# Summing the expert rows of a mixture-of-experts layer by adding scatters in DRAM

## The chip, the cores and the metric

The kernel runs on one core of a Trainium2 chip. The metric is the time of one execution on the device in microseconds (us). Five engines work side by side: TensorE (PE, with its weight loads shown as PEld), VectorE (DVE), ScalarE (ACT), GpSimd (POOL) and SyncE (SP). Each takes its own instructions in order, they wait for each other through semaphores, and 16 DMA engines move the data.

## The reference

The reference is one layer of a decoder: projections, three kinds of attention, a merge, a first layer norm, and then a mixture of experts with a second layer norm. The change concerns how the experts' results are summed. There are 512 tokens of 1024 numbers, 64 experts, and each token picks 8 experts, so an expert has 64 tokens on average.

```python
    def expert_block(args):
        tok, wb, e = args
        xb = x_pad[tok]
        h = jax.nn.silu(xb @ w_gate[e]) * (xb @ w_up[e])
        return (h @ w_down[e]) * wb[:, None].astype(xb.dtype)
...
    y = jnp.zeros((T + 1, D), x.dtype).at[buf_tok].add(yb.reshape(P, D))[:T]
    shared = (jax.nn.silu(xt @ sh_gate) * (xt @ sh_up)) @ sh_down
```

The layer ends in `x = LN(alpha*x + ffn)`, where `ffn` is the routed sum, the shared expert and a gated embedding term.

## The kernel before

After the first norm, `x1` (512 rows) stands in SBUF and in a DRAM copy `x1_dram`. The tile `acc` (four pieces of 128 rows, `acc[:, i, :]`) collects `alpha*x1`, the embedding term and the shared expert. Router code on VectorE works out which tokens an expert has. From its tables come, for each expert, a column of token numbers (`IDX`) and a column of places for its results (`IDY`).

The 64 experts run one after another in a loop of four turns per pass. With `n` the number of the expert, one turn does this on each engine:

- SP loads the weights: 2 MB of gate and up weights for expert n+4 once expert n has used its buffer (`load_gate_up`), and 1 MB of down weights (`load_down`).
- POOL issues `gather(n+4)`, an indirect DMA that fetches the tokens' rows from `x1_dram`, and `scatter(n)`, an indirect DMA that writes the expert's rows to DRAM. A row is 4 KB. Rows of unused places are skipped through the bounds check.
- PE multiplies by gate and up (`up`, 24 matmuls), turns the next expert's rows (`rows_turn`), turns the hidden values (`hidden_turn`) and multiplies by down (`down`, 8 matmuls).
- ACT copies weights (`weights_upper`, line 982) and writes the scaled result into one of two `y` buffers (`y_evac`, line 1016).
- DVE does the other half of the weights (`weights_lower`, line 1331), the hidden values, and `rows_of(n)` (line 1473), which puts the expert's places and weights into the columns that `scatter(n)` and `y_evac(n)` use. `rows_of(n)` first waits until the scatter of expert n-2 has landed, since that one used the same `y` buffer. In VectorE's order `rows_of(n)` stands ahead of `hidden_evac(n)` (line 1494), which `down(n)` needs.

In DRAM, every expert has its own rows in `y_dram` (4096 rows), so that no two scatters touch the same row and none waits for another. At the end each token's eight rows are fetched back: 32 gathers on POOL (`gather_choice`, line 733), of 128 rows each, by a table `dest` that VectorE works out early (lines 1343 to 1364). The gathers of the first choices are mixed with the last four scatters, because choice k can be read once expert 63-k is written. PE adds four of the choices and `acc` in PSUM (line 2007), VectorE adds the other four to `acc` (line 1552), and VectorE then runs the last norm on PSUM, tile by tile (lines 1559 to 1572), while SP stores the finished tiles (line 623).

If an expert has more than 128 tokens, further passes run; that doesn't happen with these inputs, so the branches are skipped.

Of the kernel before, what the change touches and what calls it, by code (L numbers as in the profile page):

```python
# [18 lines left out]
P = 128  # L19
# [16 lines left out]
YROWS = TOPK * T  # L36
PE_CHOICES, DVE_CHOICES = (7, 6, 5), (4, 3, 2, 1)
# [53 lines left out]
def build(nc, A, out):  # L91
    ctx = ExitStack()
    with ctx:
# [100 lines left out]
        def down_w(r):  # L194
# [17 lines left out]
        dest = at(51712, 32).bitcast(U32).rearrange("p (i k) -> p i k", i=NT)  # L212


        rows_at = [[40960 + D * i for i in range(NT)], [28672, 29696, 45056, 46080]]
        rows_at += [[o + D * i for i in range(NT)] for o in
                    (gu_upper_at[1], gu_upper_at[0], gu_at[3], gu_at[2], gu_at[1], gu_at[0])]

        def last_rows(i, k):
            return at(rows_at[k][i], D)  # L220

# [14 lines left out]
        dd = at(11136, 256).rearrange("p (i e) -> p i e", i=NT)  # L236
        d8 = at(11392, 32).rearrange("p (i g) -> p i g", i=NT)
# [4 lines left out]
        before = [at(11968, 64), at(12032, 64)]  # L242
        minus_p = at(12096, 1)
# [9 lines left out]
        slot_row = sm(320, 64)  # L253
# [22 lines left out]
        IDY = small2[:, 0:64]  # L276
# [10 lines left out]
        y_dram = nc.dram_tensor("y_rows", (YROWS, D), F32, kind="Internal").ap()  # L287
# [48 lines left out]
        xg_zero, rows_zero = sem("xg_zero"), sem("rows_zero")  # L336
# [11 lines left out]
        rows_summed, rows_added = sem("rows_summed"), sem("rows_added")  # L348
        choice_in = [None] + [sem(f"choice_in{k}") for k in range(1, TOPK)]
        first_choice_in = [sem(f"first_choice_in{i}") for i in range(NT)]  # L350
# [141 lines left out]
        def _(sp):  # L492
# [99 lines left out]

            def expert_loads(b):
# [34 lines left out]
        def _(pool):  # L628
# [61 lines left out]
            last_row = pool.to_reg(YROWS - 1)  # L690
# [12 lines left out]
            def scatter(b, it, r):  # L703
                n = turn(b, it, r)
                pool.wait_ge(y_out, 2 * n + 2)
                pool.sem_inc(pool_turn, 1)
                pool.indirect_dma_start(  # L707
                    y_dram, bass.IndirectOffsetOnAxis(ap=idyr[0:CAP, r:r + 1], axis=0),
                    y[0:CAP, r % 2, :], None,
                    bounds_check=last_row, oob_is_err=False).then_inc(scattered[r % 2], 16)  # L710

            def rows_but_the_last(b):
                for r in range(NR):
                    gather(b, 0, r)
                with pool.Fori(0, NEXP // NR - 1) as it:
# [3 lines left out]

            def rows_landed(b, e):  # L720

                for s in range(2):
                    pool.wait_ge(scattered[s], 16 * (NEXP // 2 * b + (e - s) // 2 + 1))

            def expert_rows(b):
# [3 lines left out]
                rows_landed(b, NEXP - 1)  # L729

            def gather_choice(k):
                for i in range(NT):
                    pool.indirect_dma_start(
                        last_rows(i, k), None, y_dram,
                        bass.IndirectOffsetOnAxis(ap=dest[:, i, k:k + 1], axis=0),
                        bounds_check=last_row, oob_is_err=False).then_inc(choice_in[k] if k else first_choice_in[i], 16)

# [1311 lines left out]
```

## Time and profile before

| What | us |
|---|---|
| Median of 3 runs (1456.93 to 1460.96) | 1458.73 |
| The profiled execution | 1451.18 |
| Its span in the trace | 1449.5 |
| PE busy (95% of the span) | 1379.2 |
| DVE busy (61%) | 890.8 |
| ACT busy (47%) | 682.9 |
| POOL busy (22%) | 325.3 |

The profiled execution is 7.55 us faster than the median. All times within the kernel below count from the start of the span of that one execution. The expert loop fills the span from about 740 to 1390 us, and what follows it is the tail.

### The profile page before, as it was taken

The page shows a single profiled execution, that of the slowest core. Times are in us where ns is not written, and L with a number is a line of the kernel's source. Part 1 is how long each engine was busy: PE and PEld are TensorE (multiplying, and loading weights), DVE is VectorE, ACT ScalarE, POOL GpSimd, SP SyncE. Part 2 cuts the span into 40 slices and gives each one's busy share as a digit, 9 for nine tenths or more (in the row PEclk, how much of TensorE's full clock was granted, in tenths as well). Part 3 has the DMA queues.
Part 4 walks back from the last instruction along what each step waited for, and adds up shares of the span by engine and source line. Part 5 has one row for each costly group of instructions (what it writes and reads, how often), then busy time and mean ns, then how long its engine had stood idle before and what let it go on. Part 6 is the DMA issues. An engine that isn't in the chain of part 4 may idle for free.

```text
span 1449.5 us, 18805 instructions
## 1 busy us (share of the span) xinstructions
PE 1379.2 (95%) x6453; PEld 967.3 (67%) x6453; DVE 890.8 (61%) x1670; ACT 682.9 (47%) x1043; POOL 325.3 (22%) x204
## 2 busy tenths in 40 slices
PE   6999999999997998999989999999999999999984
PEld 5778777567775587744457777677776767767631
DVE  3243465555565476468857677676766767667646
ACT  4343454455565351210045665656556565565510
POOL 1000000000000000000114344443444434444570
PEclk9999999999999999999999999999999999999996
DMA  9521121222203635522359999999999999999792
GB/s 313 172 78 59 59 77 49 87 80 87 88 30 78 213 117 211 178 98 113 149 184 343 376 359 372 356 370 368 364 369 359 360 366 348 373 357 363 281 367 116
DMA packets 106608, 329.25 MB, mean 227 GB/s; under 512 B 17904, under 2 KB 57392, under 8 KB 81968
## 3 DMA queue, kind: packets, MB, share of 16 engines
q1 hardware_dynamic: 79568, 269.37, 49.5%
q0 software_dynamic: 25472, 58.76, 11.9%
q8 instruction: 35, 0.57, 0.2%
q10 hardware_dynamic: 1504, 0.30, 0.1%
q14 instruction: 29, 0.24, 0.0%
HBM read 317.89 MB, written 44.04 MB: 250 GB/s over the span
## 4 chain that ended last, share of the span: by engine, by line
PE 85%; DVE 6%; ACT 3%; DMA 2%; issue 2%; POOL 1%; ACTq 0%; POOLq 0%; SPq 0%; DVEq 0%
PE bank L1962 15%; PE bank L1940 8%; PE bank L1938 8%; PE bank L1939 8%; PE bank L1597 7%; PE bank L1599 7%; PE bank L1598 7%; PE bank L1856 4%; PE bank L1873 4%; PE bank L1668 3%; PE bank L1687 2%; PE bank L1704 2%; PE bank L1759 2%; PE bank L1884 2%; PE bank L1908 1%
## 5 line engine op out<-in xcount | busy, mean ns | idle before, releaser
L1331 DVE TENSOR_TENSOR halves<-floats,halves 128x4096 fp32r<-128x4096 f32 x64 | 283.2, 4425 | 152.5 <-ACT halves L982 152.5
L707 POOL DMA_INDIRECT y_rows<-floats,small x64 | 204.9, 3201 | 339.7 <-ACT floats L1016 311.3
L1938 PE MATMUL bank<-halves,halves 128*128 128x512 f32 x512 | 231.7, 453 | 3.1 <-DVE halves L1434 1.7
L1962 PE MATMUL bank<-floats,floats 128*128 128x512 f32 x512 | 230.5, 593 | 2.4 <-DVE floats L1494 2.4
L982 ACT ACTIVATE halves<-floats 128x4096 fp32r<-128x4096 f32 x64 | 231.7, 3621 | 0.0
L1597 PE MATMUL bank<-halves,halves 128*128 128x512 f32 (+3 forms) x552 | 207.5, 376 | 4.0 <-DVE halves L1086 1.7
L1599 PE MATMUL bank<-halves,halves 128*128 128x512 f32 (+3 forms) x552 | 202.7, 367 | 0.0
L1598 PE MATMUL bank<-halves,halves 128*128 128x512 f32 (+3 forms) x552 | 202.6, 367 | 0.0
L1940 PE MATMUL bank<-halves,halves 128*128 128x512 f32 x512 | 201.5, 394 | 0.0
L1939 PE MATMUL bank<-halves,halves 128*128 128x512 f32 x512 | 199.9, 390 | 0.0
L1962 PEld LDWEIGHTS bank<-floats,floats 128*128 128x128 f32 x512 | 92.5, 190 | 94.7 <-issue 91.8
L1009 ACT ACTIVATE floats<-bank 128x256 f32<-128x256 f32 x64 | 24.6, 385 | 257.7 <-PE bank L1940 257.7
L876 ACT ACTIVATE floats<-floats,small 128x128 f32<-128x128 f32 (+6 forms) x160 | 77.1, 484 | 95.4 <-DVE small L1143 87.8
L1938 PEld LDWEIGHTS bank<-halves,halves 128*128 128x128 f32 x512 | 96.9, 189 | 35.0 <-issue 14.8
L1597 PEld LDWEIGHTS bank<-halves,halves 128*128 128x128 f32 x552 | 104.9, 190 | 21.5 <-issue 4.1
L1939 PEld LDWEIGHTS bank<-halves,halves 128*128 128x128 f32 x512 | 96.6, 189 | 31.1 <-issue 14.8
L1599 PEld LDWEIGHTS bank<-halves,halves 128*128 128x128 f32 x552 | 104.7, 190 | 17.5
L1136 DVE SCALAR_TENSOR_TENSOR floats<-floats,bank 128x256 f32<-128x256 f32 (+4 forms) x160 | 54.3, 398 | 100.4 <-PE bank L1668 100.4
L1598 PEld LDWEIGHTS bank<-halves,halves 128*128 128x128 f32 x552 | 104.9, 190 | 15.9 <-issue 0.2
L1940 PEld LDWEIGHTS bank<-halves,halves 128*128 128x128 f32 x512 | 96.1, 188 | 22.1
L667 POOL DMA_DIRECT2D gate_rows<-floats x16 | 9.0, 562 | 373.3 <-ACT floats L837 373.3
L1078 DVE TENSOR_TENSOR halves<-floats,halves 128x2048 fp32r<-128x2048 f32 (+1 forms) x26 | 59.7, 2295 | 47.4 <-ACT halves L789 47.0
(255 smaller groups left out, 1894.7 us busy)
## 6 DMA issues: line engine op xcount, KB each, us to landing
floats<-in_exp_w_gate_dram SPq DMA_DIRECT2D x64, 1024.0 KB, 5.2
floats<-in_exp_w_up_dram SPq DMA_DIRECT2D x64, 1024.0 KB, 7.9
floats<-in_exp_w_down_dram SPq DMA_DIRECT2D x64, 1024.0 KB
floats<-in_w_in_dram SPq DMA_DIRECT2D x24, 1024.0 KB, 5.3
floats<-in_nsa_w_k_dram SPq DMA_DIRECT2D x4, 1024.0 KB, 13.1
floats<-in_nsa_w_v_dram SPq DMA_DIRECT2D x4, 1024.0 KB, 10.2
gate_rows<-floats POOLq DMA_DIRECT2D x16, 256.0 KB, 3.7
floats<-gate_rows SPq DMA_DIRECT2D x4, 1024.0 KB, 24.1
```

What stands on the lines that cost most here:

```text
L707: pool.indirect_dma_start(y_dram, bass.IndirectOffsetOnAxis(ap=idyr[0:CAP, r:r + 1], axis=0), y[0:CAP, r % 2, :], None, bounds_check=last_ ...
L876: last = act.activation(row, row, ACT.Exp, bias=negm[:, s % 2, j:j + 1], accum_out=esum[:, s % 2, j:j + 1])
L982: act.activation(gu_upper(r), gu_raw(r), ACT.Copy).then_inc(e_upper, 1)
L1078: dve.tensor_tensor(lower(n, w), chunk(n, w), upper(n, w), ALU.subtract).then_inc(lower_ready, 1)
L1331: dve.tensor_tensor(gu_lower(r), gu_raw(r), gu_upper(r), ALU.subtract).then_inc(e_lower, 1)
L1597: mm(dst, sh(k), mh(k), start=(k == 0), stop=False)
L1598: mm(dst, sh(k), ml(k), start=False, stop=False)
L1599: last = mm(dst, sl(k), mh(k), start=False, stop=(k == tiles - 1))
L1938: mm(dst, xgh[:, r % 2, k, :], wh[:, :, k, :], start=(k == 0), stop=False)
L1939: mm(dst, xgh[:, r % 2, k, :], wl[:, :, k, :], start=False, stop=False)
L1940: last = mm(dst, xgl[:, r % 2, k, :], wh[:, :, k, :], start=False, stop=(k == ND - 1))
L1962: last = mm(bank[5 + half][:, :], hT[:, r % 2, k, :], dn[:, k, 512 * half:512 * half + 512], start=(k == 0), stop=(k == NF - 1))
```

## The change

The experts' rows no longer have places of their own. A DRAM tensor `sum_dram` of 512 rows holds one sum per token. SP stores `acc` there once the shared expert is in it (2 MB, semaphore `acc_stored`), and every expert's scatter adds its rows to the rows of its tokens (`compute_op=ALU.add`), by the token column `IDX`. Two experts can share a token, so a scatter first waits until the one before it has landed. After the last scatter POOL tells SP (`experts_done`), SP loads the sums back into `acc` in four DMAs of 512 KB, and VectorE runs the last norm on `acc` in SBUF. Gone are the zero fill of the end of `y_dram`, the tables `slot_row`, `dest` and `IDY`, the 32 gathers of the tail, and the additions on PE and VectorE.

```diff
@@ SP
+            sp.wait_ge(sh_used, NT)
+            sp.dma_start(sum_dram.rearrange("(i p) d -> p i d", p=P), acc).then_inc(acc_stored, 16)
...
+            sp.wait_ge(experts_done, 1)
+            for i in range(NT):
+                sp.dma_start(acc[:, i, :], sum_dram[i * P:(i + 1) * P, :]).then_inc(total_in[i], 16)
@@ POOL
-            for r in range(NR):
-                pool.dma_start(y_dram[YROWS - CAP * (NR - r):YROWS - CAP * (NR - r - 1), :],
-                               xg[0:CAP, r, :]).then_inc(rows_zero, 16)
-            pool.wait_ge(rows_zero, 16 * NR)
...
                 pool.wait_ge(y_out, 2 * n + 2)
+                if r % 2:
+                    pool.wait_ge(scattered[0], 16 * (second(b, it, r) + 1))
+                elif not (isinstance(n, int) and n == 0):
+                    pool.wait_ge(scattered[1], 16 * second(b, it, r))
                 pool.sem_inc(pool_turn, 1)
                 pool.indirect_dma_start(
-                    y_dram, bass.IndirectOffsetOnAxis(ap=idyr[0:CAP, r:r + 1], axis=0),
-                    y[0:CAP, r % 2, :], None,
-                    bounds_check=last_row, oob_is_err=False).then_inc(scattered[r % 2], 16)
+                    sum_dram, bass.IndirectOffsetOnAxis(ap=idyr[0:CAP, r:r + 1], axis=0),
+                    y[0:CAP, r % 2, :], None, compute_op=ALU.add,
+                    bounds_check=last_token, oob_is_err=False).then_inc(scattered[r % 2], 16)
...
+                if b == 0:
+                    pool.wait_ge(acc_stored, 16)
...
-                for r, choices in enumerate(([(7, 61)], [(6, 62)], [(5, 63)], [(4, 64), (3, 63)])):
-                    for k, ups in choices:
-                        pool.wait_ge(gu_done, ups)
-                        rows_landed(0, NEXP - 1 - k)
-                        gather_choice(k)
-                    scatter(0, NEXP // NR - 1, r)
-                pool.wait_ge(gu_done, NEXP)
-                for k in (2, 1, 0):
-                    rows_landed(0, NEXP - 1 - k)
-                    gather_choice(k)
-                pool.nop()
+            pool.sem_inc(experts_done, 1)
@@ DVE
-            count = bank[7][:, 256:320]
-            link(dve.tensor_copy(before[0], count))
...
-                dve.tensor_scalar(IDY, IDX, float(T), 65536.0, ALU.is_ge, ALU.mult).then_inc(index_chain, 1)
...
-                dve.tensor_copy(idyr[:, r:r + 1], IDY[:, bass.ds(e, 1)])
+                dve.tensor_copy(idyr[:, r:r + 1], IDX[:, bass.ds(e, 1)])
...
-            for k in DVE_CHOICES:
-                dve.wait_ge(choice_in[k], 16 * NT)
...
+            for i in range(NT):
+                dve.wait_ge(total_in[i], 16)
                 for c in range(2):
-                    last = dve.bn_stats(stats[:, c, :], total[c])
+                    last = dve.bn_stats(stats[:, c, :], acc[:, i, 512 * c:512 * c + 512])
@@ PE
-            for k in PE_CHOICES:
-                pe.wait_ge(choice_in[k], 16 * NT)
...
-                add_to_total(i, last_rows(i, 0), stop=True).then_inc(rows_summed, 1)
```

On POOL, one turn of the expert loop before. `floats_40960_4096` holds the gathered rows and `floats_30720_2048` the two `y` buffers:

```order
L694 REGISTER_ALU
L696 ISA [waits col_ready]
L698 DMA floats_40960_4096<-x1_rows,small 128x1024 [waits xgt_done]
L705 ISA
L707 DMA y_rows<-floats_30720_2048,small 4096x1024 [waits y_out]
```

The scatter waits for its own rows alone. The same turn on POOL now:

```order
L674 REGISTER_ALU
L676 ISA [waits col_ready]
L678 DMA floats_40960_4096<-x1_rows,small 128x1024 [waits xgt_done]
L686 ISA
L688 ISA [waits y_out]
L692 DMA sum_rows<-floats_30720_2048,small 512x1024 [waits scattered0]
```

The scatter has a second wait, for the scatter of the expert before. On SP, the place between the loads of the last norm's gains and the loop's weight loads, before:

```order
L586 DMA floats_45056_2048<-in_sh_w_down_dram 128x2x1024 [waits ple_done]
L591 DMA floats_38912_2048<-in_ln2_g_dram 128x1024 [waits sh_gu]
L591 DMA floats_38912_2048<-in_ln2_b_dram 128x1024
L566 DMA floats_12288_4096<-in_exp_w_gate_dram 128x2048 [waits gu_done]
L566 DMA floats_12288_4096<-in_exp_w_up_dram 128x2048
```

The weight loads followed at once. The same place on SP now, where `floats_32768_4096` is `acc`:

```order
L570 DMA floats_38912_2048<-in_ln2_g_dram 128x1024 [waits sh_gu]
L570 DMA floats_38912_2048<-in_ln2_b_dram 128x1024
L573 DMA sum_rows<-floats_32768_4096 128x4x1024 [waits sh_used]
L545 DMA floats_12288_4096<-in_exp_w_gate_dram 128x2048 [waits gu_done]
L545 DMA floats_12288_4096<-in_exp_w_up_dram 128x2048
```

The store of `acc` stands ahead of the weight loads, behind a wait of its own. On VectorE, the start of the last norm before:

```order
L1552 TENSOR_TENSOR floats_4096<-floats_4096,floats_1024 128x1024 [waits choice_in1,final_chain]
L1552 TENSOR_TENSOR floats_4096<-floats_4096,floats_1024 128x1024 [waits final_chain] x3
L1559 BN_STATS small<-bank 128x6 [waits final_chain,rows_summed]
L1559 BN_STATS small<-bank 128x6
L1561 BN_AGGR small<-small 128x2 [waits final_chain]
```

The norm waited for sums in PSUM. The same place on VectorE now:

```order
L1466 UNCONDITIONAL_BRANCH
L1487 BN_STATS small<-floats_4096 128x6 [waits total_in0]
L1487 BN_STATS small<-floats_4096 128x6
L1489 BN_AGGR small<-small 128x2 [waits final_chain]
L1490 TENSOR_SCALAR small<-small 128x1 [waits final_chain]
```

It waits for the first of the four loads.

## Rows read from the trace of the kernel before

**Rows 1.** The page's busy time of each engine, with share and instructions.

```profile
PE 1379.2 (95%) x6453; PEld 967.3 (67%) x6453; DVE 890.8 (61%) x1670; ACT 682.9 (47%) x1043; POOL 325.3 (22%) x204
```

**Rows 2.** Busy time by stretch of the expert loop, DMA share and GB/s last.

```profile
core 0: us, PE busy (x) PEld busy (x) DVE busy (x) ACT busy (x) POOL busy (x), PEclk, DMA share, GB/s
780.00:820.00 40.00, 40.00 (x168) 28.35 (x168) 27.94 (x36) 24.24 (x25) 17.48 (x8) 1.00 0.96 372
980.00:1140.00 160.00, 160.00 (x670) 113.82 (x669) 111.08 (x143) 96.84 (x97) 69.92 (x32) 1.00 0.93 365
```

**Rows 3.** Timeline of one turn: start, duration, engine, line, what, idle before.

```profile
903.35 3.36 POOL L707 DMA_INDIRECT y_rows<-floats,small  x1 [5.40 <-ACT floats L1016]
...
906.56 0.33 SPq L566 DMA_DIRECT2D floats<-in_exp_w_gate_dram  x1
...
907.02 1.01 POOL L698 DMA_INDIRECT floats<-x_rows,small  x1 [0.30 <-issue]
...
911.34 1.27 ACT L1016 ACTIVATE floats<-bank,small 128x512 f32<-128x512 f32 x2
...
911.49 4.42 DVE L1331 TENSOR_TENSOR halves<-floats,halves 128x4096 fp32r<-128x4096 f32 x1 [2.34 <-ACT halves L982]
...
913.43 3.35 POOL L707 DMA_INDIRECT y_rows<-floats,small  x1 [5.40 <-ACT floats L1016]
...
915.83 0.15 DVE L1473 CAST small<-small 128x1 uint32 x1
...
917.17 3.60 PE L1962 MATMUL bank<-floats,floats 128*128 128x512 f32 x8
```

**Rows 4.** The scatters' line from 900 to 1300 us: durations in ns, landing.

```profile
L707 POOL DMA_INDIRECT y_rows<-floats,small x40: 2907/3356/3360, 903.4 to 1296.2; - x40
...
DMA to landing us min/median/max: 4.7/6.6/7.6
```

**Rows 5.** The gathers' line in the same stretch.

```profile
L698 POOL DMA_INDIRECT floats<-x_rows,small x40: 1012/1014/1017, 907.0 to 1299.9; - x40
...
DMA to landing us min/median/max: 7.5/8.1/9.2
```

**Rows 6.** The first four gathers, before the loop, 720 to 735 us.

```profile
DMA to landing us min/median/max: 3.6/4.1/7.3
```

**Rows 7.** The 32 gathers of the tail (line 733).

```profile
DMA to landing us min/median/max: 4.4/5.9/9.7
```

**Rows 8.** Timeline of the tail on POOL, ACT, PE, VectorE and SP's queue.

```profile
1385.38 1.00 POOL L707 DMA_INDIRECT y_rows<-floats,small  x1 [2.98 <-DMA y_rows<-floats,small]
...
1389.03 1.27 ACT L1016 ACTIVATE floats<-bank,small 128x512 f32<-128x512 f32 x2 [4.47 <-PE bank L1962]
...
1390.41 20.87 PE L2007 MATMUL bank<-floats,small 128*128 128x512 f32 x48 [1.42 <-issue]
...
1394.24 1.28 ACT L1058 ACT_TABLE_LOAD   x1 [3.95 <-issue]
...
1426.96 1.30 DVE L1559 BATCH_NORM_STATS2 small<-bank 128x6 f32<-128x512 f32 x2 [7.30 <-PE bank L2007]
...
1431.92 14.84 SPq L623 DMA_DIRECT2D out_dram<-floats  x4
```

**Rows 9.** The four stores of the result (line 623).

```profile
DMA to landing us min/median/max: 2.6/2.6/2.6
```

**Rows 10.** Timeline before the loop on VectorE, POOL and SP's queue.

```profile
649.79 0.23 DVE L1344 COPY floats<-bank 128x64 f32<-128x64 f32 x1
...
657.18 0.69 DVE L1323 TENSOR_TENSOR floats<-floats,bank 128x512 f32<-128x512 f32 x1 [1.36 <-ACT floats L988]
...
725.48 1.07 POOL L698 DMA_INDIRECT floats<-x_rows,small  x1 [32.94 <-DVE small L1421]
...
738.74 1.28 DVE L1460 TENSOR_TENSOR floats<-floats,bank 128x512 f32<-128x512 f32 x2 [2.60 <-PE bank L1908]
...
745.87 0.33 SPq L566 DMA_DIRECT2D floats<-in_exp_w_gate_dram  x1
```

More of the change, by code:

```diff
@@ L347, in build @@
                              "ht_out", "y_done", "y_out"))
-        rows_summed, rows_added = sem("rows_summed"), sem("rows_added")
-        choice_in = [None] + [sem(f"choice_in{k}") for k in range(1, TOPK)]
-        first_choice_in = [sem(f"first_choice_in{i}") for i in range(NT)]
+        acc_stored = sem("acc_stored")
+        total_in = [sem(f"total_in{i}") for i in range(NT)]
         out_ready, stored = sem("out_ready"), sem("stored")
@@ L714, in rows_but_the_last @@
                     gather(b, 0, r)
-                with pool.Fori(0, NEXP // NR - 1) as it:
+                if b == 0:
+                    pool.wait_ge(acc_stored, 16)
+                for r in range(NR):
+                    gather(b, 1, r)
+                    scatter(b, 0, r)
+                with pool.Fori(1, NEXP // NR - 1) as it:
                     for r in range(NR):
@@ L728, in expert_rows @@
                     scatter(b, NEXP // NR - 1, r)
[L729 to L736, printed above, removed]
-            rows_but_the_last(0)
+                for s in range(2):
+                    pool.wait_ge(scattered[s], 16 * (NEXP // 2) * (b + 1))
+            expert_rows(0)
             pool.wait_ge(cnt_ready, 1)
@@ L741, in _ @@
             with pool.If(most > CAP):
-                for r in range(NR):
-                    scatter(0, NEXP // NR - 1, r)
-                rows_landed(0, NEXP - 1)
                 expert_rows(1)
@@ L1566, in _ @@
                     dve.wait_ge(ln2_in, 32)
-                for c in range(2):
-                    cols = slice(512 * c, 512 * c + 512)
-                    last = dve.scalar_tensor_tensor(acc[:, i, cols], total[c], mv[:, 0:1], ln2[:, 0, cols],
-                                                    ALU.subtract, ALU.mult)
-                flink(last)
+                flink(dve.scalar_tensor_tensor(acc[:, i, :], acc[:, i, :], mv[:, 0:1], ln2[:, 0, :],
+                                               ALU.subtract, ALU.mult))
                 dve.scalar_tensor_tensor(acc[:, i, :], acc[:, i, :], rstd, ln2[:, 1, :],
@@ L2003, in _ @@
                 pe.nop()
-            def add_to_total(i, rows, start=False, stop=False):
-                for half in range(2):
-                    last = mm(bank[2 * i + half][:, :], ident, rows[:, 512 * half:512 * half + 512],
-                              start=start, stop=stop)
-                return last
-            for k in PE_CHOICES:
-                pe.wait_ge(choice_in[k], 16 * NT)
-                for i in range(NT):
-                    if k == PE_CHOICES[0] and i == 2:
-                        pe.wait_ge(y_out, 2 * turn(0, NEXP // NR - 1, NR - 1) + 2)
-                    add_to_total(i, last_rows(i, k), start=k == PE_CHOICES[0])
-            for i in range(NT):
-                pe.wait_ge(rows_added, i + 1)
-                add_to_total(i, acc[:, i, :])
-            for i in range(NT):
-                pe.wait_ge(first_choice_in[i], 16)
-                add_to_total(i, last_rows(i, 0), stop=True).then_inc(rows_summed, 1)
 _INS = ["x", "p", "w_in", "nsa_pe_k", "nsa_w1_k", "nsa_w2_k", "nsa_pe_v", "nsa_w1_v", "nsa_w2_v", "swa_sinks",
```

63 lines of the change are left out of this document (6 added, 57 removed).

## The prediction

> **What bounds the kernel now.** I read the page's busy times first [rows 1]: PE is busy for 95% of the span. The table by stretch [rows 2] shows where it has no slack: between 780 and 1300 us PE is busy for the whole of every stretch, at a granted clock of 1.00, and the DMA share is 0.93 to 0.96 at the same time, with 365 to 372 GB/s. So the expert loop has two nearly full resources, and PE is the one that sets the pace. From one scatter's issue to the next it is 913.43 - 903.35 = 10.08 us [rows 3]; that is one expert. The tail is bound differently. PE's last expert ends when ACT takes its result at 1389.03; the last norm starts at 1426.96 and the last store is issued at 1431.92 + 14.84 = 1446.8 [rows 8]. The 38 us between 1389 and 1427 are gathers on POOL and the additions that wait for them.
>
> **What goes from the front of the loop.** VectorE's tables lie between 649.79 and 655.8, some 6 us, but there VectorE falls idle: it waits 1.36 us for ACT until 657.18 [rows 10], and that wait only gets longer. POOL's zero fill goes too, and POOL idled 32.94 us before its first gather [rows 10]. I cost both at 0. The new 2 MB store on SP waits for the shared expert, whose last addition ends at 738.74 + 1.28 = 740.0, while SP's next weight load was issued only at 745.87 [rows 10]: nothing is held behind it. Its landing is needed by the first scatter at about 762; ahead of that it holds gather 4 on POOL, whose rows PE wants some 30 us later. Cost 0; without that cover it would be the store's landing, up to some 10 us once.
>
> **The wait in the loop.** This term decides the sign. Before, scatter n waited only for its own rows. Now POOL can issue it only when scatter n-1 has landed, and the gather behind it on POOL waits too. The chain from one scatter to the next has three links:
>
> - POOL's reaction: ACT's result ends at 911.34 + 1.27 = 912.61 and the scatter's row starts at 913.43, so 0.82 us.
> - The issue itself. It lasts 3.36 us in the rows, but only because VectorE's long weight instruction (911.49 to 915.91) runs beside it: the scatter row ends 0.87 us after that, at 916.78 [rows 3]. In the tail, with no such instruction beside it, a scatter takes 1.00 us [rows 8]. A scatter that is released late misses that instruction, so I take 1.0.
> - The landing after the issue has ended, which I call L.
>
> A chain of 0.82 + 1.0 + L is longer than 10.08 if L is over 8.26 us. VectorE has nearly the same limit: `rows_of(n)`, at 915.83, waits for the scatter that was issued at 903.35, and behind it in its queue stands the hidden copy that PE's `down` at 917.17 needs [rows 3]; that scatter's issue ended at 906.71, so L over 9.1 stops VectorE, and then PE.
>
> What L is for an adding scatter the trace doesn't show. From below: a plain scatter lands at a median of 6.6 us from its start, or 6.6 - 3.36 = 3.2 after its end (1.3 to 4.2) [rows 4]. An adding one moves the same rows and reads the sums besides, so it isn't shorter. From above: reading the sums is what the gather does, the same number of rows of 4 KB from DRAM beside the same weight loads (SP issues 2 MB at 906.56, the gather follows at 907.02 [rows 3]), and it lands at 8.1 - 1.0 = 7.1 us after its end [rows 5]. Read first and then written, the adding scatter needs 7.1 + 3.2 = 10.3, or 7.1 + 4.2 = 11.3 with the slowest scatter.
>
> I take a value near the gather's end, since the reading has to be done and meets the same loads. Rows that arrive early can be written while others are read, so of the write I count the middle between the fastest and the median scatter, (1.3 + 3.2) / 2 = 2.25. L = 7.1 + 2.25 = 9.35, the chain is 11.2, and an expert takes 11.2 - 10.1 = 1.1 us more. That holds for experts 2 to 59, while weights still stream: 58 x 1.1 = 64 us longer. With a write of 1.3 the chain is 10.2 and the loop 58 x 0.14 = 8 us longer; with 4.2 it is 13.1 and 176 us; with L at 3.2 it is 0.
>
> The Trainium skill, DMA: Bandwidth & Descriptors, section Anatomy of one DMA — SWDGE (gpsimd) path, gives a fit for one such DMA of about 2.0 us plus its bytes over 436 GB/s. By it an estimate for 64 rows read and written, 0.5 MB, is 3.2 us; the loop would hide that, and the sum would be the tail's gain alone. The trace disagrees where it can: the gather moves 0.26 MB and takes 7.1 us, so under this stream the rows decide.
>
> **The tail.** The 32 gathers, the additions and their waits go. In their place: the scatter of expert 62 is issued at 1385.38 and its issue ends at 1386.4, as before. Now that the weight stream is over, reading is cheaper: 4.1 - 1.0 = 3.1 us for the gathers ahead of the loop [rows 6], 5.9 - 1.0 = 4.9 for those of the tail, which queue behind each other [rows 7]. With 1.3 to 2.25 for the write L is 4.4 to 7.2; I take 5.5, so it lands at 1391.9. ACT's last result is there at 1390.3. The last scatter follows 0.8 us later, takes 1.0 and lands 5.5 after that, at 1399.2. POOL then reads the count and passes the branches: on PE the same step took 1.42 us, on ACT up to 3.95 [rows 8]; I take 2, to 1401.2. SP loads the sums. A store of that size lands after 2.6 us [rows 9], a tail gather of it after 4.4 to 5.9 [rows 7]; 4.5 gives 1405.7. The other three loads arrive while VectorE works, since it needs (14.84 - 0.33) / 3 = 4.84 us a tile, by the distance of the stores [rows 8]. The norm's instructions stay, with an operand in SBUF instead of PSUM; I cost that at 0. The norm starts 1427.0 - 1405.7 = 21.3 us sooner. With all terms at their ends this is 13 to 28.
>
> **Sum.** Loop +64, tail -21, front 0: 43 us longer. On the execution's own 1451.18 us that is 1494; the median of the runs is 1458.73, 7.55 higher, so I forecast 1501. The own range of this case, a chain that PE can't hide, is 1463 to 1590: from L = 8.7, where the loop loses 26, to L = 10.9, where it loses some 153.
>
> **The rivals.**
>
> - **The loop hides the wait** (faster). If the reads of a scatter's rows overlap well, L stays under 8.26. For it: the fastest scatter needs 1.3 us, so between that and the limit there are 7 us for reading, and the gather's 7.1 may itself be mostly time spent behind the 2 MB of weights, which a scatter at another phase avoids. Against it: the read is added to the write, and 7.1 + 1.3 is over the limit already. It gives 1458.7 - 21.3 = 1437, down to 1431 with the shortest tail.
> - **The rows of a scatter wait for each other** (slower still). 64 rows over 16 engines are 4 each. If an engine finishes a row before it starts the next, four trips of 3.1 us [rows 6] are L = 12.4, the chain 14.2, and the loop 58 x 4.1 = 240 us longer: 1678. For it: nothing in this trace adds in DRAM. Against it: a whole gather of 64 rows takes 3.1 us there, so plain rows do overlap. The Trainium skill (DMA: Bandwidth & Descriptors, section Two DMAs through the same engine are not ordered) tells of two read-modify-write packets of one row on one queue, of which the second mostly read stale data if it followed directly; so an engine starts the next one before the first is written. That speaks against this rival too, and no run here shows it yet.
> - **The DMA engines become the bound** (no change). Per expert 365 GB/s x 10.08 us = 3.68 MB are moved; the sums' reads add 0.26. At 376 GB/s, a little above the 372 of [rows 2], 3.94 MB take 10.5 us, or 58 x 0.4 = 23 us in all, which the tail gives back: 1460.
>
> **How the numbers follow.** The chances go by L. Under 8.26: 0.35, at 1437. From there to 8.7, or the DMA bound: 0.03 still faster, 0.06 no change. From 8.7 to 10.9, the forecast: 0.42. Above, the third case included: 0.14. A measurement of this kernel tells about 0.3% (4.4 us) from no change. So faster 0.38, same 0.06, slower 0.56. The range of 8 in 10 runs from 1433, which leaves out the best tails, to 1590, which leaves out L over 10.9.
>
> **What would show each step.** In the loop, the idle time ahead of POOL's scatter should end with the scatter before instead of ACT, the scatters should be about 11.2 us apart, and VectorE's row for the next places should show idle time that a DMA ended; PE should no longer be busy all of a stretch, and the DMA rate fall to about 3.94 MB / 11.2 us = 350 GB/s. If instead the scatters stay 10.08 us apart and still wait for ACT, the first rival holds. Landing from the start should be about 10.4 us. In the tail, the norm should begin about 15 us after ACT's last result instead of 37. The forecast is wrong if the landing is under 9.3 us from the scatter's start where the issue takes 1.0, or if adding makes the issue on POOL longer, which I have at 1.0.

## The result and the profile after

The changed kernel takes 1480.22 us (median of 4 runs, 1469.49 to 1482.5), the kernel before, run beside it, 1458.37 us. The ratio is 1.0148 with a 95% interval of 1.011 to 1.0185: slower by some 22 us. The forecast was 1501, slower. The profiled execution took 1481.47 us with a span of 1479.7, so it lies 30.2 us of span above the profiled execution of before. These two executions stand 8.4 us further apart than the medians: the one of before was 7.2 us below its median, the one of after 1.2 us above.

The busy times of the changed kernel, as in [rows 1], and a stretch of the expert loop, as in [rows 2]:

```profile
PE 1361.2 (92%) x6372; PEld 961.0 (65%) x6372; DVE 872.1 (59%) x1619; ACT 685.9 (46%) x1043; POOL 204.5 (14%) x168
```

```profile
980.00:1140.00 160.00, 151.78 (x617) 106.14 (x616) 104.84 (x130) 90.64 (x87) 38.01 (x30) 1.00 0.97 339
```

PE is no longer busy for all of the stretch: it idles 8 of 160 us, at the same granted clock of 1.00, and the DMA engines move 339 GB/s instead of 365.

The adding scatters' line from 900 to 1300 us, which answers to [rows 4]: durations in ns, what ended POOL's idle time before them, who waited for them, and the time from start to landing:

```profile
L692 POOL DMA_INDIRECT sum_rows<-floats,small x37: 1572/1572/3546, 903.7 to 1295.9; - x37
its engine sat idle before it (us, times) until:
  PE bank L1796: 151.8, 19
  DMA sum_rows<-floats,small: 134.1, 17
...
who waited for it (us, times):
...
  DVE small L1408: 62.1, 34
...
DMA to landing us min/median/max: 7.7/10.2/11.8
```

37 scatters lie between 903.7 and 1295.9, so one follows the other after 392.2 / 36 = 10.89 us, where it was 392.8 / 39 = 10.07 before. The idle time that the view puts down to PE (line 1796) belongs to the landing as well: a scatter waits only for ACT's products and for the scatter before, and with the products ready for some 5 us the landing was last, 0.8 us ahead of it. L, the landing after the issue's end, is 10.2 - 1.57 = 8.6 us.

One turn, as in [rows 3]:

```profile
966.36 0.33 SPq L545 DMA_DIRECT2D floats<-in_exp_w_gate_dram  x1
...
966.77 0.15 DVE L1408 CAST small<-small 128x1 uint32 x1 [1.14 <-DMA sum_rows<-floats,small]
...
967.44 1.57 POOL L692 DMA_INDIRECT sum_rows<-floats,small  x1 [8.69 <-PE bank L1796]
967.50 0.42 DVE L1429 COPY floats<-bank 128x256 f32<-128x256 f32 x1 [0.44 <-issue]
...
968.17 3.70 PE L1885 MATMUL bank<-floats,floats 128*128 128x512 f32 x8 [1.11 <-DVE floats L1429]
...
978.22 0.15 DVE L1408 CAST small<-small 128x1 uint32 x1 [2.52 <-DMA sum_rows<-floats,small]
...
978.89 1.57 POOL L692 DMA_INDIRECT sum_rows<-floats,small  x1 [8.54 <-DMA sum_rows<-floats,small]
...
979.14 3.24 PE L1885 MATMUL bank<-floats,floats 128*128 128x512 f32 x7 [0.63 <-DVE floats L1429]
```

One landing, at about 966.6, releases three engines: VectorE's `rows_of` (line 1408), behind it the hidden copy (line 1429) for which PE's `down` (line 1885) waits, and 0.8 us after the landing POOL's next scatter. PE therefore stops 1.11 us here and 0.63 us there.

The tail, as in [rows 8]:

```profile
1442.84 1.26 ACT L978 ACTIVATE floats<-bank,small 128x512 f32<-128x512 f32 x2 [3.85 <-PE bank L1885]
1445.86 1.53 POOL L692 DMA_INDIRECT sum_rows<-floats,small  x1 [4.54 <-DMA sum_rows<-floats,small]
1454.40 1.76 SPq L606 DMA_DIRECT2D floats<-sum_rows  x4
1457.70 1.29 DVE L1487 BATCH_NORM_STATS2 small<-floats 128x6 f32<-128x512 f32 x2 [19.32 <-DMA floats<-sum_rows]
```

And the scatter of turn 59 in the kernel before and, below it, in the changed one:

```profile
1356.65 3.35 POOL L707 DMA_INDIRECT y_rows<-floats,small  x1 [5.40 <-ACT floats L1016]
```

```profile
1411.16 3.85 POOL L692 DMA_INDIRECT sum_rows<-floats,small  x1 [3.81 <-ACT floats L978]
```

With the first scatters at 761.72 before and 766.06 after (both shown further down), the 30.2 us of span divide so:

| Stretch | before | after | difference |
|---|---|---|---|
| start to scatter 0 | 761.7 | 766.1 | +4.3 |
| scatter 0 to scatter 59 | 594.9 | 645.1 | +50.2 |
| scatter 59 to the end of ACT's last result | 33.7 | 32.9 | -0.7 |
| ACT's last result to the norm | 36.7 | 13.6 | -23.1 |
| norm to the end | 22.5 | 22.0 | -0.5 |

The first line isn't the change's. Between 600 and 620 us, ahead of anything that it touches, PE's granted clock was 0.91 before and 0.66 after (last three columns: clock, DMA share, GB/s):

```profile
600.00:620.00 20.00, 17.95 (x97) 13.82 (x98) 10.00 (x69) 8.91 (x13) 2.12 (x3) 0.91 0.98 347
```

```profile
600.00:620.00 20.00, 19.31 (x89) 16.89 (x90) 5.84 (x41) 7.53 (x11) 2.11 (x3) 0.66 0.73 245
```

The lower of the clock's two levels (0.50) held from about 600 to 612 us after and for some 4 us before, both times right behind a stop of PE. SP's loads ahead of it came 1.4 us earlier than before (602.87 against 604.28), those behind it 3.4 us later (616.39 against 612.98). In the experiments below the first scatter starts anywhere from 755.4 to 770.8 us, whatever they change. The wait costs 50 us in the loop and the tail gives 23 back; without the first line 25.9 us are left, near the 21.9 of the medians.

### The profile page after: what moved, and what is told of

Its sections match the earlier page's. It is cut to its first block and busy times, and to the rows that moved or that the text cites. A ratio compares the mean times of both kernels' runs of the same rounds, so it can differ in the third digit from the quotient of the medians.

```text
span 1479.7 us, 18575 instructions
## 1 busy us (share of the span) xinstructions
PE 1361.2 (92%) x6372; PEld 961.0 (65%) x6372; DVE 872.1 (59%) x1619; ACT 685.9 (46%) x1043; POOL 204.5 (14%) x168
## 5 line engine op out<-in xcount | busy, mean ns | idle before, releaser
L1885 PE MATMUL bank<-floats,floats 128*128 128x512 f32 x512 | 237.7, 608 | 37.4 <-DVE floats L1429 35.6
L692 POOL DMA_INDIRECT sum_rows<-floats,small x64 | 113.7, 1777 | 496.1 <-DMA sum_rows<-floats,small 247.4
L978 ACT ACTIVATE floats<-bank,small 128x512 f32<-128x512 f32 x128 | 81.1, 689 | 32.5 <-PE bank L1885 32.0
## 6 DMA issues: line engine op xcount, KB each, us to landing
floats<-in_exp_w_up_dram SPq DMA_DIRECT2D x64, 1024.0 KB, 10.1
```

Of the source, the lines that this page charges most:

```text
L692: pool.indirect_dma_start(sum_dram, bass.IndirectOffsetOnAxis(ap=idyr[0:CAP, r:r + 1], axis=0), y[0:CAP, r % 2, :], None, compute_op=ALU.a ...
L978: act.activation(y[:, r % 2, 512 * half:512 * half + 512], bank[5 + half][:, :], ACT.Copy, scale=wgr[:, r:r + 1]).then_inc(y_out, 1)
L1885: last = mm(bank[5 + half][:, :], hT[:, r % 2, k, :], dn[:, k, 512 * half:512 * half + 512], start=(k == 0), stop=(k == NF - 1))
```

## The experiments

### Is it the adding, or the wait?

All experiments change the kernel after. First the adding alone is taken away, the wait stays. The rows then overwrite the sums, so the output isn't the sum:

```diff
-                    y[0:CAP, r % 2, :], None, compute_op=ALU.add,
+                    y[0:CAP, r % 2, :], None,
```

> The changed kernel with plain scatters: each still waits for the one before, but writes its rows over the sums instead of adding them (so the output is not the sum). Theory (the chain through the landing of an adding scatter sets the loop's pace): a plain scatter issues in about 1.0 us and lands about 3.2 us after that, so the chain 0.8 + 1.0 + 3.2 = 5.0 us hides in PE's 10.08 us; first to last scatter falls from 645 to about 595 us, the whole to about 1480 - 50 = 1430 us. Rival (it is the waiting in series on POOL, with the gather behind the scatter, whatever the DMA does): the loop stays at about 10.9 us an expert, 1480 us. Rival (the added 2 MB store, loads and the rest of the front cost the time): no change either.

1430.31 us, ratio to before 0.979 (0.974 to 0.983). The scatters of 900 to 1300 us:

```profile
L692 POOL DMA_INDIRECT sum_rows<-floats,small x40: 2819/3263/3337, 901.6 to 1294.7; - x40
...
DMA to landing us min/median/max: 5.0/6.4/8.4
```

They are 393.1 / 39 = 10.08 us apart, and land 6.4 - 3.26 = 3.1 us after the issue. So the waiting as such costs nothing, and the tail alone is worth some 26 us. Only the landing of an adding scatter makes the wait long.

Then the wait alone is taken away; the same rows are added, to two tensors in turn:

```diff
-                if r % 2:
-                    pool.wait_ge(scattered[0], 16 * (second(b, it, r) + 1))
-                elif not (isinstance(n, int) and n == 0):
-                    pool.wait_ge(scattered[1], 16 * second(b, it, r))
...
-                    sum_dram, bass.IndirectOffsetOnAxis(ap=idyr[0:CAP, r:r + 1], axis=0),
+                    sums[r % 2], bass.IndirectOffsetOnAxis(ap=idyr[0:CAP, r:r + 1], axis=0),
...
-                dve.wait_ge(total_in[i], 16)
+                dve.wait_ge(total_in[i], 32)
+                flink(dve.tensor_tensor(acc[:, i, :], acc[:, i, :], xg[:, i, :], ALU.add))
```

> The adding scatters stay, but the even experts add to one tensor and the odd ones to another (zeroed before the loop), and no scatter waits for the one before it, only for the last but one through its buffer; at the end both tensors are loaded and VectorE adds them (4 additions of about 1.25 us, one of them ahead of the first norm). The same rows are read, added and written by the DMA engines. Theory (the chain in series): two landings of 8.6 us now share two periods, the loop is back at about 10.1 us an expert, about 595 us first to last scatter, the whole 1430 to 1445 us. Rival (the DMA engines are the bound, or adding rows slows the weight stream): the loop stays at 10.5 to 10.9 us an expert, the whole 1465 to 1485 us.

1439.14 us, 0.986 (0.983 to 0.989). The adding scatters now land 12.1 us from their start, longer than PE's turn, but PE hardly minds: it waits 1.0 us in all for VectorE between 820 and 1300 us, and the scatters are 395.2 / 39 = 10.13 us apart. The DMA engines carry all the added rows at PE's pace, which refutes that they are the bound. The next run joins this with the edit after it.

### VectorE's part

`rows_of` is moved behind the hidden copy:

```diff
                     if before is not None:
                         hidden_evac(b, *before)
+                        rows_of(b, *before)
                     hidden_all(b, it, r)
...
-                    rows_of(b, it, r)
```

> The changed kernel, with VectorE's copy of a scatter's places and weights put behind its hidden copy instead of ahead of it, so that the wait for the landing no longer stands ahead of what PE waits for in VectorE's queue. Theory (the chain on POOL sets the pace, VectorE only passes it on): the period stays at 10.8 to 11.0 us, because POOL still waits for the scatter before, and PE's stop only moves to another place; 1475 to 1485 us. Rival (VectorE's stall is what stops PE, and POOL's chain has room): the period falls to about 10.1 us, about 1430 to 1440 us.

1458.87 us, 1.0015 (0.998 to 1.0045): some 20 us better than the changed kernel. Neither expectation holds. PE still stops, now for the instruction of VectorE behind `rows_of` (line 1369), 14.3 us in all from 780 to 1385 us. Every scatter still waits for the one before, but the distance is 388.5 / 37 = 10.50 us, since L has fallen to 9.6 - 1.57 = 8.0:

```profile
L692 POOL DMA_INDIRECT sum_rows<-floats,small x38: 1572/1572/1573, 902.8 to 1291.3; - x38
...
  DMA sum_rows<-floats,small: 260.7, 36
...
DMA to landing us min/median/max: 8.9/9.6/10.9
```

So L is no constant of the adding scatter, and the theory of a fixed chain has fallen. Both edits together:

> Both edits: two sums without the wait for the scatter before, and VectorE's copy of places behind its hidden copy. Theory (chain in series): as with two sums alone, 1430 to 1445 us, or a few us better if the landing of the last but one scatter (about 8.6 us after its issue) still reaches VectorE late in some turns. Rival (DMA engines the bound): 1465 to 1485 us.

1433.22 us, 0.982 (0.978 to 0.986). In 980 to 1140 us PE is busy for all 160.00 us. A repeat, with another kernel beside it that shortens the end, is told further down.

Next, VectorE asks only for the landing four turns back, as there are four columns of places, and ACT for the one two turns back:

```diff
-                    dve.wait_ge(scattered[r % 2], 16 * second(b, it, r))
+                    dve.wait_ge(scattered[r % 2], 16 * (second(b, it, r) - 1))
...
                 act.wait_ge(ycol_ready, n + 1)
+                if not (isinstance(n, int) and n < 2):
+                    act.wait_ge(scattered[r % 2], 16 * second(b, it, r))
```

> The changed kernel, with VectorE's copy of the places waiting for the scatter four turns back instead of two (there are four places for it); ACT's copy of the products waits for the scatter two turns back in its stead. Each scatter still waits for the one before. Moving the copy on VectorE has shortened the period from 10.98 to about 10.5 us, with a landing of 8.0 instead of 8.6 us after the issue. Theory (VectorE's wait stops PE at the moment when the landing also frees the next scatter, so that the weight loads, which follow PE, come together with the scatter): without any wait on VectorE the landing is again about 8.0, the period 10.3 to 10.5, 1450 to 1462 us. Rival (it was only the place of the copy, and PE has to stop for as long somewhere): 10.9 us and 1475 to 1485 us. Second rival (VectorE's wait was all there is, POOL's chain would fit): 10.1 us, 1430 to 1440 us.

1452.88 us, 0.999 (0.995 to 1.002), L = 9.3 - 1.57 = 7.7. In one stretch PE no longer stops at all, in the next it does:

```profile
980.00:1140.00 160.00, 160.00 (x668) 113.78 (x667) 110.69 (x142) 96.86 (x95) 92.52 (x32) 1.00 1.01 365
1140.00:1300.00 160.00, 157.67 (x647) 110.43 (x646) 106.97 (x140) 96.48 (x94) 75.61 (x31) 0.99 0.98 352
```

This kernel is called the one with four places below. How such a stop begins shows in the timeline of another one, at 868 us:

```profile
868.58 4.43 DVE L1295 TENSOR_TENSOR halves<-floats,halves 128x4096 fp32r<-128x4096 f32 x1 [2.51 <-ACT halves L944]
...
868.89 5.56 POOL L692 DMA_INDIRECT sum_rows<-floats,small  x1 [5.05 <-DMA sum_rows<-floats,small]
...
885.82 1.54 PE L1798 MATMUL bank<-small,floats 128*128 128x128 f32 x8 [2.20 <-DMA floats<-x_rows,small]
```

At 1032.55 a scatter starts 1.37 us ahead of VectorE's long weight instruction and is issued in 1.57 us; this one has slipped to where it meets that instruction. The issue takes 5.56 us instead of 1.57, the landing comes 13.8 us from the start, and ACT waits 4.11 us for it. PE itself stops 2.20 us, for the rows of the gather that stands behind this scatter on POOL. All four stops of PE between 780 and 1385 us are of this kind.

### What the landing depends on

A third of the weights is left out of the loop; the old down weights are used again, so the output is wrong:

```diff
+                if not isinstance(n, int):
+                    sp.nop().then_inc(wd_in[r % 2], 16)
+                    return
                 sp.dma_start(down_w(r), A["exp_w_down"][0, bass.ds(e, 1)].rearrange(
```

> The changed kernel, but from turn 4 on the experts' down weights are not loaded any more (1 MB of the 3.1 MB of weights an expert; the old ones are used again, so the output is wrong). The adding scatter and all waits stay. Theory (a landing of 8.6 us is a scatter's rows waiting among the weights on the DMA engines): with a third of the stream gone the landing after the issue falls to about 5 to 6.5 us, the chain 0.8 + 1.57 + 6 = 8.4 us is under 10.08, and the loop is back at about 10.1 us an expert, 1425 to 1440 us. Rival (an adding scatter's rows wait for each other, whatever streams beside them): the landing stays at about 8.6 and the loop at 10.9 us an expert, about 1480 us.

1436.00 us, 0.987 (0.981 to 0.993). The loop is back at 394.7 / 39 = 10.12 us a turn, but L is 9.3 - 1.57 = 7.7, not 5 to 6.5. The landing is 0.9 us shorter than in the changed kernel, which is just enough; the size was expected wrongly.

The loads are held back until the scatter's issue is done:

```diff
+                if not isinstance(n, int):
+                    sp.wait_ge(rows_issued, n - NR + 1)
                 for w, name in enumerate(("exp_w_gate", "exp_w_up")):
...
                     bounds_check=last_token, oob_is_err=False).then_inc(scattered[r % 2], 16)
+                pool.sem_inc(rows_issued, 3 if isinstance(n, int) and n == 0 else 1)
```

> The changed kernel, with SP holding the gate and up loads of turn k (2 MB) until the scatter of turn k - 6, the one that is next at that moment, has been issued; in the changed kernel they are issued about 2 us ahead of that. Theory (a scatter lands later the closer it comes behind 2 MB of loads): the landing falls under 8 us, the period to 10.1 to 10.5, 1435 to 1462 us. Rival (only how much the DMA engines carry in a period counts, not the order): the landing stays at 8.4 to 8.8 and the time at 1475 to 1485 us, or a little above, as the loads come later.

1521.98 us, 1.045 (1.038 to 1.052): the opposite of the theory. The 2 MB now start right with the scatter, and it lands 11.4 us from its start, L = 9.8:

```profile
1014.53 1.57 POOL L695 DMA_INDIRECT sum_rows<-floats,small  x1 [7.83 <-DMA sum_rows<-floats,small]
1014.53 0.33 SPq L548 DMA_DIRECT2D floats<-in_exp_w_gate_dram  x1
```

The loads in turn wait for the scatter, so the turn grows to 390.7 / 33 = 11.84 us. In the run before this one the 2 MB also started within 1 us of the scatter, and L was 7.7, so at this place the third of the stream was worth some 2 us. What fits both runs is that a scatter lands the later the more of a load goes out while it is under way.

The gather that follows a scatter is made to wait for ACT's next products. It then starts 4.7 us after the scatter's issue instead of 0.3, and ends 1.5 us ahead of the next scatter (medians from 900 to 1300 us):

```diff
                     for r in range(NR):
+                        pool.wait_ge(y_out, 2 * turn(b, it, r) + 2)
                         gather(b, it + 1, r)
...
                 n = turn(b, it, r)
-                pool.wait_ge(y_out, 2 * n + 2)
```

> The changed kernel, with POOL issuing a turn's gather only when ACT has the products of that turn, about 3.5 us after the scatter before, instead of 0.3 us after it. Theory (the gather's rows, issued right behind the scatter's, take a part of the landing): the landing falls by up to 2 us, the period to 10.1 to 10.5 us, 1435 to 1460 us. Rival (the weights alone make the landing): 8.4 to 8.8 us and 1475 to 1485 us.

1479.05 us, 1.016 (1.010 to 1.023), L = 10.1 - 1.57 = 8.5. That the gather is issued right behind the scatter doesn't make the landing. Its rows now go out just ahead of the next scatter, so that they take nothing from a landing isn't shown.

### What sends the first scatter late

In the changed kernel scatter 0 was released by ACT as before, and still nearly every scatter of the loop came late. Its beginning, on POOL and VectorE:

```profile
763.89 4.43 DVE L1293 TENSOR_TENSOR halves<-floats,halves 128x4096 fp32r<-128x4096 f32 x1 [1.69 <-ACT halves L944]
...
766.06 3.74 POOL L692 DMA_INDIRECT sum_rows<-floats,small  x1 [11.53 <-ACT floats L978]
...
774.79 4.42 DVE L1293 TENSOR_TENSOR halves<-floats,halves 128x4096 fp32r<-128x4096 f32 x1 [2.51 <-ACT halves L944]
...
776.75 3.90 POOL L692 DMA_INDIRECT sum_rows<-floats,small  x1 [5.62 <-ACT floats L978]
...
784.72 1.26 ACT L978 ACTIVATE floats<-bank,small 128x512 f32<-128x512 f32 x2
...
789.88 1.58 POOL L692 DMA_INDIRECT sum_rows<-floats,small  x1 [7.87 <-DMA sum_rows<-floats,small]
...
801.53 0.15 DVE L1408 CAST small<-small 128x1 uint32 x1 [2.07 <-DMA sum_rows<-floats,small]
```

The kernel before starts here with this scatter:

```profile
761.72 3.12 POOL L707 DMA_INDIRECT y_rows<-floats,small  x1 [11.42 <-ACT floats L1016]
```

Scatter 1 of the changed kernel comes in time but is issued beside VectorE's instruction: 3.90 us, and the landing 12.3 us from its start, at 789.1. Scatter 2's rows were ready at 784.72 + 1.26 = 785.98, and it starts 3.9 us after that, where 0.8 would do; VectorE first waits in the turn after, at 801.53.

The same happens twice more in this trace. Scatter 16 has nearly caught up, only 1.2 us behind ACT's products, and meets VectorE's instruction:

```profile
941.06 4.43 DVE L1293 TENSOR_TENSOR halves<-floats,halves 128x4096 fp32r<-128x4096 f32 x1 [2.51 <-ACT halves L944]
...
943.39 3.55 POOL L692 DMA_INDIRECT sum_rows<-floats,small  x1 [5.61 <-DMA sum_rows<-floats,small]
...
955.84 1.57 POOL L692 DMA_INDIRECT sum_rows<-floats,small  x1 [7.57 <-DMA sum_rows<-floats,small]
```

It lands 11.6 us from its start, and the next one is late again; scatter 52, at 1335.52, fares alike (issue 3.73, landing 12.3). So the long issue not only makes the first scatter late, it also throws back those that recover.

A fix should be to cut that instruction (`weights_lower`) in four, tried first together with the four places:

```diff
-                dve.tensor_tensor(gu_lower(r), gu_raw(r), gu_upper(r), ALU.subtract).then_inc(e_lower, 1)
+                for c in range(4):
+                    w = slice(ND * F // 2 * c, ND * F // 2 * (c + 1))
+                    last = dve.tensor_tensor(gu_lower(r)[:, w], gu_raw(r)[:, w], gu_upper(r)[:, w], ALU.subtract)
+                last.then_inc(e_lower, 1)
```

> One sum, each scatter behind the one before, VectorE's copy of the places waiting four turns back; and VectorE's long weight instruction (4.43 us) in four pieces. In the one with four places, PE is busy all of many stretches, but at three scatters in the loop the issue fell beside the long instruction and took up to 5.56 us instead of 1.57, ACT and PE stopped, and 3 x some 5 us went. Theory (the long instruction holds POOL's issue): with pieces an issue beside them takes at most about 2.7 us, the stops go, first to last scatter 597 to 605 instead of 612 us, the whole 1435 to 1446 us. Rival (the pieces follow each other without a gap, POOL gets no turn between them): issue up to 5.5 us as before, 1449 to 1460 us.

1428.75 us, 0.982 (0.978 to 0.986), better than expected. The scatters are 392.9 / 39 = 10.07 us apart, and more of them wait for ACT again (23) than for a landing (14):

```profile
L692 POOL DMA_INDIRECT sum_rows<-floats,small x40: 1572/1782/2459, 902.8 to 1295.7; - x40
its engine sat idle before it (us, times) until:
  ACT floats L980: 150.3, 23
  DMA sum_rows<-floats,small: 92.5, 14
...
DMA to landing us min/median/max: 5.8/7.2/10.1
```

The issue costs 1.78 us beside the four pieces, and L is 7.2 - 1.78 = 5.4. One turn shows where the scatter stands:

```profile
790.11 4.63 DVE L1297 TENSOR_TENSOR halves<-floats,halves 128x1024 fp32r<-128x1024 f32 x4 [2.42 <-ACT halves L944]
...
792.07 1.84 POOL L692 DMA_INDIRECT sum_rows<-floats,small  x1 [6.60 <-ACT floats L980]
...
795.16 0.33 SPq L545 DMA_DIRECT2D floats<-in_exp_w_gate_dram  x1
```

The scatter starts 6.5 us after the last 2 MB did (785.52), and its issue is over at 793.91, 1.25 us before the next ones start. In the two sums a scatter starts at the same place, but its issue of 3.94 us ends 0.79 us after the next loads have begun, and L is 8.2. Last, the four pieces alone:

> The changed kernel with one edit: VectorE's long weight instruction in four pieces. VectorE's copy of the places waits two turns back, as in the changed kernel. With four places and four pieces the scatters were issued in about 1.8 us and landed 6.4 us after that, so that they kept PE's pace (1428.75 us). Theory (the long issue beside VectorE's instruction starts it: scatters 0 and 1 of the changed kernel have issues of 3.7 and 3.9 us and landings of 5.1 and 8.4, so that scatter 2 comes late, and from then on every one waits): the pieces alone keep the scatters in PE's pace, and a landing 8.2 us after its start is in time for VectorE, which asks for it about 12 us after; first to last scatter 595 to 600 us, the whole 1427 to 1436 us. Rival (VectorE's wait for the landing two turns back is a cause of its own): a first scatter that is late makes VectorE and PE stop again, 610 to 645 us, 1445 to 1480 us.

1442.78 us, 0.990 (0.987 to 0.993), most of the way but between the two ranges expected. In its profiled execution, of 1434.21 us, the loop is as hoped: scatters 393.0 / 39 = 10.08 us apart, L = 8.2 - 1.78 = 6.4, and PE never waits for VectorE. Scatter 1, whose late landing began it in the changed kernel, now lands 9.1 us from its start, at 789.3, just 0.1 us before scatter 2's products are ready, and ACT releases that one:

```profile
780.19 1.84 POOL L692 DMA_INDIRECT sum_rows<-floats,small  x1 [6.74 <-ACT floats L978]
...
790.25 1.85 POOL L692 DMA_INDIRECT sum_rows<-floats,small  x1 [6.49 <-ACT floats L978]
```

So the shorter issue alone can keep the loop at PE's pace, by a narrow margin. The other five executions, of 1438.23 to 1467.36 us, have no trace, so where their time goes stays open. The median is worse than with the four places as well, and the intervals don't meet; that fits a cost of VectorE's wait two turns back on top, but doesn't show it.

### A shorter end

The two sums with `rows_of` later, with the loads and additions at the end taken apart (POOL also reads the count ahead of the loop), and the same without that, again:

```diff
-            sp.wait_ge(experts_done, 1)
-            for i in range(NT):
-                sp.dma_start(acc[:, i, :], sum_dram[i * P:(i + 1) * P, :]).then_inc(total_in[i], 16)
-                sp.dma_start(xg[:, i, :], odd_dram[i * P:(i + 1) * P, :]).then_inc(total_in[i], 16)
+            for s, to in enumerate((acc, xg)):
+                sp.wait_ge(experts_done, s + 1)
+                for i in range(NT):
+                    sp.dma_start(to[:, i, :], sums[s][i * P:(i + 1) * P, :]).then_inc(total_in[i], 16)
...
+            for i in range(1, NT):
+                pool.wait_ge(total_in[i], 32)
+                pool.tensor_tensor(acc[:, i, :], acc[:, i, :], xg[:, i, :], ALU.add).then_inc(odd_added, 1)
```

> Two sums with VectorE's copy of the places later (1433 us), and a shorter end: POOL reads the count before the loop instead of after the last landing, SP loads the even sums as soon as the even scatters have landed and the odd ones behind them, and POOL adds the odd sums of tiles 1 to 3 (VectorE only those of tile 0). Theory: the 3.6 us between the last landing and the loads fall under 1 us, and VectorE's three additions of 1.2 us go from its row: 5 to 7 us less, about 1427 us. Rival (POOL's additions are slow beside VectorE's norm and stop it): no gain, 1430 to 1440 us.

> Two sums with VectorE's copy of the places later, once more, beside the version with the shorter end on the same chip: 1430 to 1437 us.

1431.21 us, 0.983 (0.978 to 0.987), and 1436.70, 0.986 (0.982 to 0.990). The shorter end can't be told apart from the same kernel without it. Loading the even sums earlier put them beside the last odd scatter, which landed 8.4 us from its start, and POOL's three additions took 8.90 us beside VectorE's norm.

## Why the prediction came out as it did

**The sign was right, for the mechanism that it named.** A scatter waits for the one before, the chain of reaction, issue and landing is longer than PE's turn, and the tail doesn't give it back. Both halves are shown apart: the tail without the chain is about 1430, the added rows without the wait 1433 to 1439.

**Loop, forecast +64, measured +50.2.** The reaction was 0.80 (0.82). The issue was 1.57, not 1.0: adding makes it longer on POOL, a case that the prediction had named as one that would break it. L was 8.6, not 9.35. The chain is 0.8 + 1.57 + 8.6 = 11.0 against 11.2, and about 0.85 us a turn were lost where 1.1 had been put. Two errors partly cancelled, so that the loop came this near is in part luck.

**The step that failed** is "A scatter that is released late misses that instruction, so I take 1.0". It describes the late state, in which the changed kernel runs, and never asks what puts a scatter there. Scatters 0 and 1 weren't late. They met VectorE's instruction and had issues of 3.74 and 3.90 us, and [rows 3, 4] had shown such a long issue, 3.36, for every scatter of the loop; with 12.3 us to landing, scatter 2 was late. At PE's pace the limit on L was therefore 10.08 - 0.8 - 3.9 = 5.4 us, not 8.26. With the instruction in four pieces it is 10.08 - 0.8 - 1.78 = 7.5, above the 6.4 measured, and in the one execution that was profiled the loop keeps PE's pace, with the same adding scatters and the same waits.

**L was taken as one number between two bounds.** The gather's 7.1 plus part of a write came near, but L goes with the place of the scatter against the 2 MB loads: 5.4 and 6.4 when its issue ends before them (four pieces), 8.2 where a long issue runs into the next loads (the two sums), 8.0 and 7.7 when it starts some 2 to 5 us after the last ones (`rows_of` later, four places), 8.6 at about 1 us, 9.8 when both start together. The Trainium skill's fit for one DMA (DMA: Bandwidth & Descriptors, Anatomy of one DMA — SWDGE (gpsimd) path), an estimate of 3.2 us, fits the end, where the stream is over: the last scatter landed 4.9 - 1.53 = 3.4 us after its issue.

**VectorE's limit** was rightly placed (`rows_of`, then the hidden copy, then PE) and put too high: PE stops for it with L at 8.6, below the 9.1 named, as a late scatter also lands later against PE's turn. With it freed (four places), the distance from scatter 0 to scatter 59 falls from 645.1 to 611.6, 33 of the 50 us. But L falls along with it, from 8.6 to 7.7, so the two limits don't act apart. The prediction had VectorE's as a second one behind the chain; in the changed kernel the view of the waits puts down to it 35.1 of the 35.4 us for which PE waited between 780 and 1420 us.

**Tail, forecast -21.3, measured -23.1** by the milestones. The terms moved: the last scatter started 1.76 us after ACT, behind the landing before it, and landed 3.4 us after its issue instead of 5.5; from there to SP's loads it took 3.6, not 2; the loads needed 3.3, not 4.5.

**Front, forecast 0.** Nothing there is seen to belong to the change; the 4.3 us of this execution go with the lower clock.

**The rivals.** "The loop hides the wait" is wrong for this kernel but was the nearest: its reason, that a scatter at another phase avoids the weights, is what the run with four places and four pieces shows, and its 1437 compares with 1428.75. "The rows of a scatter wait for each other" would have L at 12.4 whatever streams; it fell to 3.4 in the tail. "The DMA engines become the bound" is refuted by a loop with all the added rows at 365 GB/s and PE busy 160.00 of 160.

## What to carry to other kernels

A new wait in a loop with a full engine must be followed from its first turn: the first turn that is late decides the place of those behind it, and a place beside a big load can keep them late. Before pricing a DMA that GpSimd issues, look at what VectorE runs beside it; cutting one long instruction of VectorE in four turned this change from 22 us slower to 29 us faster, together with a wait that asks no earlier than the buffers need. When the landing time is the question, measure it at the place in the turn where it will stand.

## What the runs showed of the hardware

With no long VectorE instruction beside it, an adding indirect scatter of some 64 rows takes 1.53 to 1.57 us to issue, a plain one 1.00. At the same place of the turn and beside the same stream, an adding one lands 8.2 us after its issue (two sums), a plain one 3.1.

An indirect DMA's issue stretches beside VectorE's 4.43 us instruction with two SBUF operands: 3.9 us, and 5.56 where the two began together; beside four pieces of it, 1.78. The Trainium skill (SBUF — State Buffer, section Who interferes with whom) says that a VectorE instruction with two SBUF inputs contends with a GpSimd instruction that reads SBUF; the trace agrees, if the reading of the scatter's indices and rows counts as such. The same section infers that descriptor generation isn't stalled by it; here the issue as a whole is, by 2.3 to 4.0 us, and no run tells its reading from its descriptors.

Beside POOL's three additions, 8.90 us together, one of the 1.28 us instructions of VectorE's norm took 3.24.

```profile
1406.74 8.90 POOL L746 TENSOR_TENSOR floats<-floats 128x1024 f32<-128x1024 f32 x3 [11.82 <-DMA floats<-odd_rows]
```

```profile
1410.20 3.24 DVE L1519 SCALAR_TENSOR_TENSOR floats<-floats,small,floats 128x1024 f32<-128x1024 f32 x1
```
